# The last RMSNorm of a two-layer decoder trunk: its factor applied behind the transposes, the output stored by token tiles

### What is the reference?

```python
def rmsnorm(x, g):
    xf = x.astype(jnp.float32)
    y = xf * lax.rsqrt(jnp.mean(xf * xf, axis=-1, keepdims=True) + EPS)
    return (y * g.astype(jnp.float32)).astype(x.dtype)

def trunk(x, ...):
    for l in range(DEPTH):
        x = x + 0.5 * rmsnorm(swiglu(rmsnorm(x, g[0]), w_ffn_gu[l, 0], w_ffn_down[l, 0]), g[1])
        ...
        x = x + rmsnorm(y, g[3])
        x = x + 0.5 * rmsnorm(swiglu(rmsnorm(x, g[4]), w_ffn_gu[l, 1], w_ffn_down[l, 1]), g[5])
        ...
    return rmsnorm(x, final_norm_g), ...
```

### What does the change do?

The gain is applied on ScalarE (`yT = xT * gain`) as each residual tile is done, beside its square, and TensorE transposes tiles of `yT` that have no norm in them yet. The squares go to eight tiles of their own (`sqe`). GpSimd adds the first seven of them to `acc`, VectorE adds the eighth, and five matmuls with `acc` as weights and one column of ones give the sums with the tokens on the partitions, one column for each token tile. Root and reciprocal are taken of these five columns, and the factor is applied as a scalar of the partition when the transposed blocks are copied out of PSUM, one half of each token tile by ScalarE and the other by VectorE. SyncE stores each of the five token tiles when its two halves are there. The last token tile is the last 128 tokens, of which 32 rows are stored.

```diff
--- before.py
+++ after.py
@@ -224,6 +224,11 @@
         mL = at("mL", [P, KD, NM], M20 + 29 * 1024, F32R)
         rawm = at("rawm", [P, 4, U], M10 + 30720)
         stage = at("stage", [P, NCH + 1, 512], M10 + 20480)
+        sqe = at("sqe", [P, KD, T], H0)
+        rowr = at("rowr", [P, 2, NCH + 1], H0 + 8 * tile_b)
+        ROWS = 1 + DEPTH * 4 * 2 + GD * (NCH + 1)
+        SQUARES = 12 * KD + KI
+        row0 = [min(t * P, T - P) for t in range(NCH + 1)]
 
         ident, ones = con[:, 0:P], con[:, P:2 * P]
         causal = con[:, 2 * P:3 * P]
@@ -542,7 +547,14 @@
                 ffn(l, 1)
                 if l == 0:
                     wide(ph["kv"], A["w_kv_shared"])
-            sp.wait_ge(s["y_out"], 32)
+            for t in range(NCH + 1):
+                sp.wait_ge(s["f_ev"], t + 1)
+                sp.wait_ge(s["blk_evac"], ROWS + t + 1)
+                if t < NCH:
+                    sp.dma_start(O["y_prompt"].rearrange("a (t p) d -> t (a p) d", p=P)[t], xnat[:, t, :]).then_inc(s["y_out"], 16)
+                else:
+                    sp.dma_start(O["y_sample"].rearrange("b t d -> (b t) d"), xnat[P - NS:P, t, :]).then_inc(s["y_out"], 16)
+            sp.wait_ge(s["y_out"], 16 * (NCH + 1))
 
 
         @block.scalar
@@ -968,18 +980,17 @@
                 if l == 0:
                     kv_rows()
                     wide(ph["kv"], between=next_rows)
-            stats(x_of, x_ready, KD, D)
-
-
+            for k in range(KD):
+                x_ready(k)
+                act.activation(sqe[:, k, :], xT[:, k, :], ACT.Square).then_inc(s["sq_ready"], 1)
+                act.activation(yT[:, k, :], xT[:, k, :], ACT.Copy, scale=col(120)(k)).then_inc(s["hi_ready"], 1)
+            assert n.sq == SQUARES
+            act.wait_ge(s["sq_used"], n.sq + KD + 1)
+            act.activation(rowr[:, 0, :], PS[:, 4, 0:NCH + 1], ACT.Sqrt, bias=epsc, scale=1.0 / D).then_inc(s["rt_ready"], 1)
+            act.wait_ge(s["rb_ready"], n.norm + 1)
             for t in range(NCH + 1):
-                rows_ = P if t < NCH else NS
-                for h in range(2):
-                    act.wait_ge(s["f_tr"], 2 * t + h + 1)
-                    act.activation(xnat[0:rows_, t, h * 512:(h + 1) * 512], PS[0:rows_, (2 * t + h) % 4, :], ACT.Copy).then_inc(s["f_ev"], 1)
-            act.wait_ge(s["f_ev"], 2 * NCH + 2)
-            act.dma_start(O["y_prompt"].rearrange("a (t p) d -> p (a t) d", p=P), xnat[:, 0:NCH, :]).then_inc(s["y_out"], 16)
-            act.dma_start(O["y_sample"].rearrange("b t d -> (b t) d"), xnat[0:NS, NCH, :]).then_inc(s["y_out"], 16)
-            act.wait_ge(s["y_out"], 32)
+                act.wait_ge(s["f_tr"], (1, 2, 3, 4, 6)[t])
+                act.activation(xnat[:, t, 0:512], PS[:, (0, 2, 5, 7, 1)[t], :], ACT.Copy, scale=rowr[:, 1, t:t + 1]).then_inc(s["f_ev"], 1)
 
 
         @block.tensor
@@ -1542,18 +1553,27 @@
                     pe.wait_ge(s["rt_ready"], n.norm)
                     wide(ph["kv"], (0, P, 2 * P, 3 * P, T - P), H24, L24, KV_BANKS)
                     pe.wait_ge(s["blk_evac"], n.blk + 1)
-            stats(KD)
-            roots_out(rt)
-            pe.wait_ge(s["t_ready"], n.t - n.unscaled + KD)
+            for k in range(KD):
+
+
+                h = k // 4
+                pe.wait_ge(s["hi_ready"], n.t + k + 1)
+                for t in range(3 - h):
+                    tr = pe.transpose(PS[:, 2 * t + h + (t == 2), k % 4 * P:(k % 4 + 1) * P], yT[:, k, t * P:(t + 1) * P], ident)
+                    if k == KD - 1:
+                        tr.then_inc(s["f_tr"], 1)
+            pe.wait_ge(s["t_ready"], n.t - n.unscaled + 1)
             for t in range(NCH + 1):
-                rows_ = P if t < NCH else NS
-                for h in range(2):
-                    m = 2 * t + h
-                    if m >= 4:
-                        pe.wait_ge(s["f_ev"], m - 3)
-                    for k in range(4):
-                        tr = pe.transpose(PS[0:rows_, m % 4, k * P:(k + 1) * P], yT[:, 4 * h + k, t * P:t * P + rows_], ident)
-                    tr.then_inc(s["f_tr"], 1)
+                mm = pe.matmul(PS[:, 4, t:t + 1], acc[:, row0[t]:row0[t] + P], ones[:, 0:1], start=t == 0, stop=t == NCH)
+            mm.then_inc(s["sq_used"], 1)
+            for bank, t, h in ((6, 2, 1), (7, 3, 0), (0, 3, 1), (1, 4, 0), (2, 4, 1)):
+                if bank == 1:
+                    pe.wait_ge(s["blk_evac"], ROWS + 1)
+                elif bank < 6:
+                    pe.wait_ge(s["f_ev"], 1 + bank // 2)
+                for k in range(4):
+                    tr = pe.transpose(PS[:, bank, k * P:(k + 1) * P], yT[:, 4 * h + k, row0[t]:row0[t] + P], ident)
+                tr.then_inc(s["f_tr"], 1)
 
 
         @block.vector
@@ -2124,10 +2144,15 @@
                                 folded_low(k, gain(1, 0))
                     wide(ph["kv"], KV_BANKS, between=next_rows)
                     n.t += KD
-            inverse()
-            spread_roots()
-            for k in range(KD):
-                scaled(y_of, x_of, col(120))(k).then_inc(s["t_ready"], 1)
+            dve.wait_ge(s["sq_ready"], SQUARES + KD)
+            dve.wait_ge(s["sq_used"], SQUARES + KD)
+            dve.tensor_tensor(acc[:, :], acc[:, :], sqe[:, KD - 1, :], ALU.add).then_inc(s["t_ready"], 1)
+            dve.wait_ge(s["rt_ready"], n.norm + 1)
+            dve.reciprocal(rowr[:, 1, :], rowr[:, 0, :]).then_inc(s["rb_ready"], 1)
+            dve.wait_ge(s["rb_ready"], n.norm + 1)
+            for t in range(NCH + 1):
+                dve.wait_ge(s["f_tr"], (1, 2, 3, 5, 7)[t])
+                dve.tensor_scalar(xnat[:, t, 512:1024], PS[:, (1, 3, 6, 0, 2)[t], :], rowr[:, 1, t:t + 1], None, ALU.mult).then_inc(s["blk_evac"], 1)
 
 
         @block.gpsimd
@@ -2344,6 +2369,11 @@
             far_rows(1)
             y_sums()
             ffn()
+            for k in range(1, KD - 1):
+                pool.wait_ge(s["sq_ready"], n.sq + k + 1)
+                if k > 1:
+                    pool.wait_ge(s["sq_used"], n.sq + k + 1)
+                pool.tensor_tensor(acc[:, :], sqe[:, 0, :] if k == 1 else acc[:, :], sqe[:, k, :], ALU.add).then_inc(s["sq_used"], 1)
 
 
 # ---- launch: one core; inputs and outputs as the reference has them ----
```

### What does the profiler show before the change?

The page is one execution under the profiler, slowest core; times in us unless marked ns, Lnnn a source line. Parts: engine busy times, 40 slices in busy tenths (PEclk is TensorE's granted clock), DMA queues, the critical chain, the costliest instruction groups (busy, mean ns, idle before and its releaser), DMA issues.

```text
span 3215.2 us, 55998 instructions
## 1 busy us (share of the span) xinstructions
PE 2968.4 (92%) x22680; PEld 2760.6 (86%) x22680; DVE 1438.6 (45%) x2117; ACT 1144.5 (36%) x1631; POOL 251.9 (8%) x388
## 2 busy tenths in 40 slices
PE   6999998999998889989999899999899688899996
PEld 5799998888887758979999689999797478799996
DVE  4444423787877233254432534442433153544423
ACT  3433322555554333243332314332212243333322
POOL 0000000122223110000000000000000201000000
PEclk9999999999998999989999899999899898899998
DMA  6332322234342343223322142322321702222331
GB/s 209 128 88 85 91 84 79 67 95 110 83 115 76 113 144 105 85 60 88 88 88 85 57 146 85 91 86 88 120 85 48 271 17 85 68 86 85 89 89 53
DMA packets 444966, 306.60 MB, mean 95 GB/s; under 512 B 12516, under 2 KB 415644, under 8 KB 444700
## 3 DMA queue, kind: packets, MB, share of 16 engines
q1 hardware_dynamic: 421780, 231.03, 24.8%
q0 software_dynamic: 19744, 69.48, 6.4%
q10 hardware_dynamic: 3328, 4.47, 0.4%
HBM read 282.73 MB, written 22.20 MB: 95 GB/s over the span
## 4 chain that ended last, share of the span: by engine, by line
PE 81%; DVE 10%; issue 3%; ACT 3%; DMA 2%; ACTq 0%; SPq 0%; POOL 0%; DVEq 0%; POOLq 0%
PE PS L993 61%; PE PS L1083 5%; PE PS L1269 4%; DVE yT L1599 1%; PE PS L1157 1%; PE PS L1183 1%; PE PS L1202 1%; DVE xT L1615 1%; PE PS L1451 1%; DMA kvn<-kvs 1%; PE PS L1461 1%; DVE Lh L1926 1%; DVE Lh L1928 1%; DVE wlo L1567 1%; PE PS L1017 1%
## 5 line engine op out<-in xcount | busy, mean ns | idle before, releaser
L1567 DVE TENSOR_TENSOR wlo<-raw,whi 128x1024 fp32r<-128x1024 f32 (+2 forms) x401 | 488.6, 1219 | 759.7 <-ACT whi L562 750.5
L993 PE MATMUL PS<-hH,whi 128*128 128x272 f32 x3280 | 683.8, 290 | 11.0 <-DVE M L1994 3.8
L993 PE MATMUL PS<-hH,wlo 128*128 128x272 f32 x3280 | 682.3, 290 | 0.0
L993 PE MATMUL PS<-hL,whi 128*128 128x272 f32 x3280 | 680.0, 289 | 0.0
L562 ACT ACTIVATE whi<-raw 128x1024 fp32r<-128x1024 f32 (+2 forms) x401 | 413.1, 1030 | 625.7 <-PE PS L993 554.3
L993 PEld LDWEIGHTS PS<-hH,whi 128*128 128x128 f32 x3280 | 519.8, 190 | 15.2 <-issue 13.6
L993 PEld LDWEIGHTS PS<-hL,whi 128*128 128x128 f32 x3280 | 519.5, 190 | 0.0
L993 PEld LDWEIGHTS PS<-hH,wlo 128*128 128x128 f32 x3280 | 515.6, 190 | 0.0
L993 PE MATMUL PS<-H,whi 128*128 128x272 f32 x1984 | 412.4, 289 | 5.0 <-DVE L L2036 2.5
L993 PE MATMUL PS<-H,wlo 128*128 128x272 f32 x1984 | 412.1, 289 | 0.0
L993 PE MATMUL PS<-L,whi 128*128 128x272 f32 x1984 | 410.7, 289 | 0.0
(11 more groups left out here) (374 smaller groups left out, 3259.0 us busy)
## 6 DMA issues: line engine op xcount, KB each, us to landing
raw<-in_w_ffn_gu SPq DMA_DIRECT2D x176, 512.0 KB, 3.8
kvr<-in_cache_mem_kv POOLq DMA_DIRECT2D x32, 1024.0 KB, 8.6
raw<-in_w_in_a SPq DMA_DIRECT2D x57, 512.0 KB, 4.0
raw<-in_w_ffn_down SPq DMA_DIRECT2D x64, 448.0 KB, 3.5
rawm<-in_w_mem_kv SPq DMA_DIRECT2D x32, 512.0 KB, 4.0
raw<-in_w_ffn_down SPq DMA_DIRECT2D x32, 512.0 KB, 3.7
raw<-in_w_out_a SPq DMA_DIRECT2D x24, 512.0 KB, 3.7
raw<-in_w_in_b SPq DMA_DIRECT2D x20, 512.0 KB, 3.8
```

Source lines behind the costliest of these rows:

```text
L993: mm = pe.matmul(PS[:, bank + h, 0:HT], w[:, slot, k * P:(k + 1) * P], x[:, h * HT:(h + 1) * HT], start=first and w is whi and x is hi_k, ...
L1567: dve.tensor_tensor(wlo[:, slot, 0:nk * P], src, whi[:, slot, 0:nk * P].bitcast(F32), ALU.subtract).then_inc(s["w_lo"], 1)
```

### How long did it take before?

| | before |
|---|---|
| median of 3 runs | 3219.97 us (3214.92 to 3222.21) |
| profiled execution | 3216.91 us, span 3215.2 us |
| TensorE matmul busy | 2968.4 us, 92% |
| VectorE busy | 1438.6 us, 45% |
| ScalarE busy | 1144.5 us, 36% |
| GpSimd busy | 251.9 us, 8% |
| TensorE clock granted, mean | 0.957 |
| chain that ended last | PE 81%, DVE 10%, issue 3%, ACT 3%, DMA 2% |

### What was predicted before the run?

The prediction took the tail to be bound by a serial chain of waits through every engine, then one large store. Ending that store near 3202.3 instead of 3215.2 saved 13 us, about 12.5 with handovers: 3207.5 us expected, between 3202 and 3213.

### What happened to the run time?

Run time stayed within half a per cent, down by 0.31%.

The changed kernel took 3212.39 us in the median of 16 runs (3205.42 to 3214.62), the kernel before 3220.06 us on the same chip (3214.92 to 3224.19, 16 runs). The ratio of the runs of both is 0.9969, 95% interval [0.9963, 0.9976], some 10 us less. The two medians by themselves differ by 7.67 us (0.9976), which is the slow end of that interval.

The account below looks back on a forecast made before the run.

Parts of the forecast that it names:

- what leaves the path: Tail: wide reciprocal (1.01 us), spreading the roots (about 1.7), eight scalings (about 5.6 with a fetch gap) and most transposes removed.
- the transposes: Tail: most of the 40 transposes would leave the serial path and run beside the residual; no separate size given.
- the root and reciprocal of five columns: Tail, behind the small sums: root and reciprocal would run from 3193.6 to 3194.2 us.
- the store stays limited by transfer: Kernel's end: tiles ready within 3 us, faster than moved; store starts at 3194.9, ends near 3202.3, against 3215.2 before.
- the residual would take as long as before: Last residual: tiles keep coming every 1.34 us (scaling 0.69, add 0.65), with GpSimd's adds of 1.37 us nearly keeping up.
- slow adds: GpSimd's adds of squares in the tail: at a pace of 1.66 us, about 2 us of the gain would be lost.
- the way to no gain at all: Residual stage: GpSimd and VectorE hinder each other, adds take some 3.5 us, time near 3220; no separate chance given.
- the five small sums: Tail, behind VectorE's add of the last squares: the sums would run from 3192.6 to 3193.6 us.
- The handover of five stores: Store at the kernel's end: handovers would lower the summed gain from 13 us to about 12.5.

### Why was the prediction right on the time and wrong on two of its terms?

**The outcome.** The time fell by a ratio of 0.9969 [0.9963, 0.9976], about 10 us (7.7 us between the medians); 12.5 us had been forecast. 3207.5 us was expected, between 3202 and 3213, and 3212.39 was measured: inside, near the slow end. The range had been put down mostly to the spread of the runs, but 3.7 us of the miss are terms of the tail, taken up below, so the time came out inside by the width of the range and not by the sum. The main cause of the gain is the one named: in the series of waits behind the last residual add, a reciprocal of 136 columns, the spreading of the roots over all partitions, eight scalings and half of the transposes give way to steps on five columns, and the store starts before the last tile is ready. This stretch went from 25.6 to 13.5 us in the profiles. Both parts are shown alone. With the norm's new path and one store at the end, the tail (from the first scaling of the last residual to the end) went from 36.3 to 30.75 us, 5.55 us less, ratio 0.9985 [0.9976, 0.9993]. With the old norm and the store by token tiles it went to 31.75 us, 4.55 us less, ratio 0.9986 [0.9977, 0.9995]. Together the tail is 27.1 us, 9.2 us less.

**Right: what leaves the path, but for the transposes, and the root and reciprocal of five columns.** The forecast had most of the 40 transposes run beside the residual; 20 did, and the other 20 stand behind the sums for 4.28 us. It also took 3189.0 us for the last residual tile, which is the end of the seventh add into `xT`; the eighth ended at 3189.61. Its sum went by GpSimd's adds and does not change by that. From the end of the sums to the start of the first copy 0.56 us passed (3203.10 to 3203.66), where 0.6 had been counted.

**Right: the store stays limited by transfer.** From the issue of the first store (3204.49) to the end passed 7.7 us, where 7.4 (3202.3 less 3194.9) had been counted from the first whole tile; the four stores of 512 KB land 2.7 to 4.6 us after their issue (median 3.7), the small one 3.6. The DMA engines moved 386 to 421 GB/s through most of this, as the one large store did before the change (397 to 416). In the forecast the tiles were to be ready 0.75 us one behind the other, the last 3.0 us behind the first; the last half tile came at 3208.15, 3.7 us behind the first tile, since its transposes run behind the sums at a TensorE that was granted a clock of 0.69 in this stretch.

**Wrong: the residual would take as long as before.** This is the step that failed. The forecast let residual tiles come every 1.34 us, beside GpSimd's adds, and put the price of slow adds (1.66 us, about 2 us of the gain) only on GpSimd's side and outside its sum; that VectorE itself would be held up was named only as the way to no gain at all. The residual went from 10.7 to 13.7 us. With GpSimd's adds left out of the changed kernel it was back at 10.7 us, with none of VectorE's 48 adds into `xT` over 720 ns against a slowest of 1850 with them, and the tail was 24.4 instead of 27.1 us. What collides is VectorE's add of two operands in SBUF with a GpSimd instruction that reads SBUF: with fills in place of the adds (GpSimd writes only) no VectorE add was over 720 ns; with copies of one operand the residual took 12.5 us. An add of VectorE that begins during such an instruction ends 0.58 us behind it (0.64 us is its whole time alone); one that was already running (3189.11 to 3189.83, GpSimd's add from 3189.27) is not held up. GpSimd waits in its turn: its first two adds in this stretch, of 1.75 and 1.64 us where the median before the change was 1.37, end 1.2 us behind the VectorE add that was running when they began. The two alternate, and a residual tile takes 1.78 us for 1.33. The Trainium skill, page SBUF — State Buffer, section Who interferes with whom, says just this: a VectorE instruction with two SBUF inputs contends with a GpSimd instruction that reads SBUF, and not with one that only writes; the traces agree, with 1.09 us for the add against 0.64, and 0.64 beside fills.

Both sides of the collision set the start of the sums. In the changed kernel VectorE's add of the last squares, which waits for GpSimd's last add (3199.92), ended at 3200.75, and the last transposes beside the residual, which wait for the residual itself, at 3200.80. So the 2 us named for slow adds of GpSimd did come, as the sums started 2.0 us later than counted, and by these two ends a residual at its old pace would not by itself have brought them forward.

Not all of the 3.0 us of the residual are lost by the collision, since GpSimd would have been late without it too. Its adds of 1.37 us with 0.14 between them (3191.02 to 3191.16) take 1.51 us a tile where residual tiles come every 1.33; six of them from 4.2 us into the tail end at 13.1, VectorE's add at 13.9 and the sums could start at about 14.0 us, by this sum. They started at 15.7 (3200.80 - 3185.06), so the collision cost about 1.7 us net; this figure is worked out, as the run without adds (sums from 13.3 us) takes away both.

**Wrong: the size of the five small sums.** They were put at 1.0 us and took 2.29. These rows are the sums in the tile view of the changed kernel (min/median/max ns), the granted clock in the view by stretches, and two groups of the transposes ahead of the sums in TensorE's timeline:

```profile
L1567 PEld LDWEIGHTS PS<-con,acc x10: 287/333/333, 3200.8 to 3202.7; 128*128 128x128 f32 x10
L1567 PE MATMUL PS<-con,acc x10: 352/352/373, 3200.8 to 3202.7; 128*128 128x1 f32 x10
```

```profile
core 0: us, PE busy (x) PEld busy (x) DVE busy (x) ACT busy (x) POOL busy (x), PEclk, DMA share, GB/s
...
3200.80:3203.10 2.30, 2.29 (x11) 2.30 (x12) 0.00 (x0) 0.00 (x0) 0.00 (x0) 0.50 0.00 0
3203.10:3212.20 9.10, 4.26 (x20) 3.96 (x20) 3.76 (x6) 3.37 (x6) 0.00 (x0) 0.69 0.65 247
```

```profile
3192.99 0.90 PE L1562 MATMUL PS<-con,yT 128*128 128x128 f32 x3 [0.88 <-ACT yT L986]
3194.77 0.69 PE L1562 MATMUL PS<-con,yT 128*128 128x128 f32 x2 [0.88 <-ACT yT L986]
```

Each of the five sums stands in the trace as two passes, each a load of 128x128 weights and a matmul of one column, and the ten passes took 2.29 us, 0.23 us each. The records of the loads overlap (ten of 333 ns in 2.30 us), so it is the interval that counts. The granted clock was 0.50 (1.2 GHz, the lower level), as in the 15.8 us before, in which TensorE was busy for 6.39. That a pass puts out only one column did not make it cheap: at the same clock a transpose, with 128 columns, adds 0.21 us (three take 0.90, two 0.69). The 1.0 us of the forecast is what five such passes would take, and there are ten; that is worked out from these rows, as the forecast gave no working for the term.

**Where the 3.7 us between forecast and trace are.** The tail was forecast at 23.4 us (3202.3 - 3178.9) and is 27.1. The sums start 2.0 us later than counted (15.7 against 13.7), they take 1.3 us more, and the copies and the store behind them 0.4 us more. This sum closes. The handover of five stores had been put at a further 0.5 us, so that 12.5 us were forecast for the whole.

**What stays open.** The 10.1 us of the two parts alone are 0.9 us over the 9.2 of both. The store by tiles gained 4.55 us under the old norm and 3.6 under the new one (30.75 to 27.1). That fits the time between the first store's issue and the last half tile, 4.9 us with the old norm (3205.76 to 3210.62) and 3.7 with the new (3204.49 to 3208.15): the sooner the last tile follows the first, the less an early start brings. No run shows this by itself. Each tail is read from one profile; the residual, at least, came out the same again, 13.7 us in the changed norm with one store and 10.7 us in the old norm with its store by tiles. The times agree with the tails (ratio 0.9969 is 10.0 us, 7.7 to 11.9, against 9.2) but could not tell them apart by themselves.

### What carries over to other kernels?

Work handed to GpSimd is only beside the critical path if what it reads in SBUF does not meet VectorE's instructions with two SBUF operands: look at the other engine's instructions in that stretch, and count each meeting as a wait of the one that begins second for the rest of the other's instruction, on both sides. A factor of the token is best applied where the tokens lie on the partitions, as a scalar of the copy that is needed anyway, and a last store is worth cutting into tiles as soon as the first tile is ready some microseconds before the last. Count the passes of a small f32 matmul, two for each here, and price a pass by one measured at the clock of that stretch, not by its columns.

### What did the runs show of the hardware that was not expected?

- VectorE's add of two SBUF operands, 128x544 f32: 0.64 us alone, 1.09 us when it meets a GpSimd add, up to 1.85 us; it ended 0.58 us behind the end of the GpSimd instruction, behind an add and behind a copy alike. An add that began ahead of GpSimd's instruction was not held up. Its scaling with one operand in PSUM took 0.69 us with or without GpSimd.
- GpSimd pays too: 1.64 us for an add that begins during one of VectorE's, against a median of 1.37 before the change, and 0.95 us for such a copy against 0.64.
- GpSimd's fills (0.55 us each for 128x544) held up none of VectorE's adds.
- An f32 matmul of one column with 128x128 weights stands in the trace as two passes and took 0.46 us at the granted clock of 0.50, 0.23 us a pass; a pass with 128 columns (a transpose) added 0.21 us there.
